# A two-layer hybrid backbone: the first products by column chunks, and the expert sums between the layers moved off TensorE

### What is the reference?

```python
for l in range(DEPTH):                                   # DEPTH = 2
    m = silu(cond) @ w_ada[l] + b_ada[l]                 # six rows of 1024: prompt, and latents
    h = x * (1 + m[1]) + m[0]
    proj = h @ w_in[l]                                   # 1024 x 3584
    mixed = concat(diff_attention, chunk_mlp, hgrn)      # three head groups from proj
    x = layer_norm(ALPHA * x + m[2] * (mixed @ w_out), ln_g[0], ln_b[0])
    h = x * (1 + m[4]) + m[3]
    y = moe_ffn(h)                                       # 16 experts, top 2 of a group:
                                                         # y[token] = w1 * row1 + w2 * row2
    x = layer_norm(ALPHA * x + m[5] * y, ln_g[1], ln_b[1])
```

### Which lines change?

Head: for each of four chunks of 256 columns the shift and scale columns of w_ada, the same columns of x, and the rows of w_in that belong to them are loaded together; TensorE makes the modulation of the chunk, transposes x and multiplies it into five accumulators, one for each tile. Partial sums of the modulation rows stand in four groups of partitions, and a small matrix `group_sum` adds them as they are turned. The loads of constants move from ScalarE to SyncE, behind the chunks and the next two weights, and the parameters of a layer are issued after its gate units.

Between the layers: ScalarE multiplies the first gathered row with its weight, VectorE adds the second; the diagonal matrices and the sums of TensorE stay only in the last layer, with the matrices made after the third expert block. Tile t + 1 is normalised before the gate evacuation of tile t - 1, and the first half of a gate product is issued before the next tile's transposes. Two of the three input weights of the next layer are loaded only after the last gather has landed, and the third as soon as its slot is free. The rows of the last norm are loaded later, and ScalarE's skipped overflow blocks have no wait and no drain.

```diff
-    return l * (144, 128, 176)[j] + (16 + 16 * uses + (16 if j == 2 else 0))
+    return l * (144, 128, 176)[j] + (16 * uses + (16 if j == 2 else 0))
...
-        by_weight = view(12288, 10 * P, "p (a r) -> p a r", a=10)
+        by_weight = prm[:, 0:10 * P].rearrange("p (a r) -> p a r", a=10)
...
+        first_w = [view(6144 + i * SLOT, SLOT, "p (k c) -> p k c", k=KD) for i in range(4)]
+        first_row = view(22528, 4 * W, "p (i c) -> p i c", i=4)
...
+        def first_ada(i, m):
+            return bass.AP(A["w_ada"].tensor, m * D + i * 256, [[6 * D, P], [P * 6 * D, KD], [1, 256]])
+
+        def first_in_block(i, c0):
+            return bass.AP(A["w_in"].tensor, 2 * i * (P * NIN) + c0, [[NIN, P], [P * NIN, 2], [1, 256]])
...
-            for q in range(4):
-                sp.dma_start(s3(slots4[q], 2), ada_piece(0, q)).then_inc(landed4[q], 16)
-            for g in range(4):
-                sp.dma_start(mrow[32 * g:32 * g + 32, :], ada_bias(0, g)).then_inc(bias_in, 16)
+            sp.dma_start(ident, A["cst"][:, C_ID:C_ID + P]).then_inc(ident_in, 16)
+            first = s3(slotA(SLOT_OF[0]))
+            for i in range(4):
+                cs = slice(256 * i, 256 * i + 256)
+                for m in range(2):
+                    sp.dma_start(first_w[i][:, :, m * 256:m * 256 + 256], first_ada(i, m)).then_inc(ada_in[i], 16)
+                sp.dma_start(x[:, :, cs], A["x"].rearrange("(t p) d -> p t d", p=P)[:, :, cs]).then_inc(first_in[i], 16)
+                for h, nm in enumerate(("I", "G")):
+                    sp.dma_start(first[:, 2 * i:2 * i + 2, 256 * h:256 * h + 256],
+                                 first_in_block(i, COLS[nm])).then_inc(first_in[i], 16)
+                if i == 0:
+                    sp.wait_ge(row_zero, 1)
+                    for m in range(2):
+                        sp.dma_start(first_row[0:2, :, m * 256:m * 256 + 256],
+                                     bass.AP(A["b_ada"].tensor, m * D, [[0, 2], [256, 4], [1, 256]])).then_inc(bias_in, 16)
+            sp.sem_inc(landedA[SLOT_OF[0]], 32)
...
-                    elif l == 0:
-                        until(sp, ada_mm, b + 1)
+                    elif l == 0 and b:
                         input_weights(l, b)
+                        if b == 2:
+                            sp.dma_start(cst[:, P:], A["cst"][:, P:]).then_inc(cst_in, 16)
+                            sp.wait_ge(row_ready, 4)
+                            sp.dma_start(lbt, A["lbT"]).then_inc(consts, 16)
+                            sp.dma_start(lamb, bass.AP(A["diff_lambda"].tensor, 0, [[0, P], [1, DEPTH * 256]])
+                                         .rearrange("p (l f d) -> p l f d", l=DEPTH, f=4)).then_inc(lam_in, 16)
+                            sp.dma_start(maskf, A["masks"]).then_inc(consts, 16)
+                            sp.dma_start(rw[:], A["w_router"].rearrange("(k p) e -> p k e", p=P)).then_inc(consts, 16)
+                            sp.dma_start(rbias[:], rows("router_bias", 0, NE)).then_inc(consts, 16)
...
-                    for b in (1, 2, 0):
-                        until(sp, *moe_used(l, NM - NSLOT + SLOT_OF[b]))
-                        input_weights(l + 1, b)
+                    until(sp, *moe_used(l, NM - NSLOT + SLOT_OF[0]))
+                    input_weights(l + 1, 0)
...
+                    until(sp, cmb_in[NT - 1], l * 32 + 32)
+                    for b in (1, 2):
+                        input_weights(l + 1, b)
...
+            def first_rows(i):
+
+                pe.wait_ge(ada_in[i], 32)
+                if i:
+                    pe.wait_ge(first_mod, i)
+                    pe.wait_ge(prompt_evac, 2 * i)
+                for kk in range(2):
+                    for g in range(4):
+                        mm = pe.matmul(bank(5)[32 * g:32 * g + 32, :], condW[:, 4 * kk + g, :], first_w[i][:, 4 * kk + g, :],
+                                       start=kk == 0, stop=kk == 1)
+                mm.then_inc(ada_mm, 1)
+
+            def first_turn(i):
+
+                pe.wait_ge(first_in[i], 48)
+                for kk in range(2):
+                    k = 2 * i + kk
+                    if i:
+                        pe.wait_ge(tr_evac, k - 1)
+                    for t in range(1, NT):
+                        mm = pe.transpose(bank(6 + kk)[:, (t - 1) * P:t * P], x[:, t, k * P:(k + 1) * P], ident)
+                    mm.then_inc(tr_done, 3 if k == KD - 1 else 1)
+
+            def first_columns(i):
+
+                pe.wait_ge(row_ready, i + 1)
+                if i == 0:
+                    pe.wait_ge(sum_ready, 1)
+                for kk in range(2):
+                    for m in range(2):
+                        pe.matmul(bank(5)[:, (2 * kk + m) * 4:(2 * kk + m) * 4 + 4],
+                                  first_row[:, i, m * 256 + kk * P:m * 256 + (kk + 1) * P], group_sum, start=True, stop=True)
+                pe.wait_ge(first_in[i], 48)
+                for kk in range(2):
+                    k = 2 * i + kk
+                    mm = pe.transpose(bank(5)[:, (kk + 1) * P:(kk + 2) * P], x[:, 0, k * P:(k + 1) * P], ident)
+                mm.then_inc(prompt_tr, 1)
+
+            def first_products(k, tiles):
+
+                w = s3(slotA(SLOT_OF[0]))
+                for t in tiles:
+                    if t:
+                        pe.wait_ge(tr_evac, k + 1)
+                    else:
+                        pe.wait_ge(prompt_evac, k + 1)
+                    mm = pe.matmul(bank(t), hT[:, k, t * P:(t + 1) * P], w[:, k, :], start=k == 0, stop=k == KD - 1)
+                    if k == KD - 1:
+                        mm.then_inc(pj_done, 1)
+
+            first_rows(0)
+            first_turn(0)
+            first_columns(0)
+            for i in range(4):
+                first_products(2 * i, range(NT))
+                if i < 3:
+                    first_rows(i + 1)
+                first_products(2 * i + 1, (0, 1, 2))
+                if i < 3:
+                    first_columns(i + 1)
+                    first_turn(i + 1)
+                first_products(2 * i + 1, (3, 4))
...
-                if l == 0:
+                if l:
                     turn_x(0)
-                    pe.wait_ge(ada_ready, 1)
-                    turn_modulation(mrow, 1)
-                else:
-                    for t in range(3):
-                        combine(l - 1, t)
-                    turn_x(0)
-                    combine(l - 1, 3)
-                for t in range(NT):
-                    if t + 1 < NT:
-                        turn_x(t + 1)
-                    gate_unit(t)
-                    if l and t == 0:
-                        combine(l - 1, 4)
+                    landed(0)
+                    for t in range(NT):
+                        bank_free(t)
+                        pe.wait_ge(tr_evac, nth(l, N_TR, 2 * t + 1))
+                        unit_part(t, range(4))
+                        if t + 1 < NT:
+                            turn_x(t + 1)
+                        pe.wait_ge(tr_evac, nth(l, N_TR, 2 * t + 2))
+                        unit_part(t, range(4, KD)).then_inc(pj_done, 1)
...
-            act.dma_start(cst[:], A["cst"]).then_inc(cst_in, 16)
-            act.dma_start(x[:], A["x"].rearrange("(t p) d -> p t d", p=P)).then_inc(x_in, 16)
-            act.dma_start(maskf, A["masks"]).then_inc(consts, 16)
-            act.dma_start(rw[:], A["w_router"].rearrange("(k p) e -> p k e", p=P)).then_inc(consts, 16)
-            act.dma_start(rbias[:], rows("router_bias", 0, NE)).then_inc(consts, 16)
-            act.dma_start(lbt, A["lbT"]).then_inc(consts, 16)
-            act.dma_start(lamb, bass.AP(A["diff_lambda"].tensor, 0, [[0, P], [1, DEPTH * 256]])
-                          .rearrange("p (l f d) -> p l f d", l=DEPTH, f=4)).then_inc(lam_in, 16)
             act.wait_ge(cond_in, 16)
             act.wait_ge(cond_zero, 1)
             act.activation(condW[:, :, 0:2], condT[:], ACT.Silu).then_inc(cond_ready, 1)
+            def scale_first(l, t):
+                act.wait_ge(cmb_in[t], l * 32 + 32)
+                row = expert_rows[t][0]
+                act.activation(row, row, ACT.Copy, scale=wt[:, t, 0:1]).then_inc(row_scaled, 1)
+
+            def last_norm_rows(l):
+                act.wait_ge(*moe_used(l, NM - NSLOT + 3))
+                for m in range(2):
+                    act.dma_start(lnb2[:, m, :], rows(("ln_g", "ln_b")[m], l * 2048 + D, D)).then_inc(ln2_in, 16)
...
-                act.dma_start(ag, rows("attn_norm_g", l * 128, 128)).then_inc(prm_in, 16)
...
+                def parameters():
+                    act.dma_start(ag, rows("attn_norm_g", l * 128, 128)).then_inc(prm_in, 16)
...
+                def first_turned(i):
+
+                    act.wait_ge(first_mod, i + 1)
+                    for kk in range(2):
+                        k = 2 * i + kk
+                        act.wait_ge(tr_done, k + 1)
```

(124 more changed lines are left out.)

27 lines of the change are left out of this document (2 added, 25 removed).

### What did one profiled run look like?

The page is one execution under the profiler, slowest core; times in us unless marked ns, Lnnn a source line. Parts: engine busy times, 40 slices in busy tenths (PEclk is TensorE's granted clock), DMA queues, the critical chain, the costliest instruction groups (busy, mean ns, idle before and its releaser), DMA issues. The chain is left out here.

```text
span 1911.8 us, 23543 instructions
## 1 busy us (share of the span) xinstructions
PE 1699.5 (89%) x8956; PEld 838.9 (44%) x8956; DVE 730.1 (38%) x1138; ACT 370.6 (19%) x689; POOL 301.6 (16%) x397
## 2 busy tenths in 40 slices
PE   2999999978897899999799999997879889998994
PEld 0464454545544333333244545545554443333431
DVE  0015756646556211111051465773664641110105
ACT  1313222124201000000132331222341000000004
POOL 0002235500000000001130121661000000000014
PEclk9999999979997999999999999999899889999997
DMA  9530121264401999999911211115502069998984
GB/s 359 201 129 1 50 91 50 88 256 180 174 22 55 359 397 380 370 395 342 366 67 45 106 45 52 46 50 222 203 11 90 33 229 397 398 394 323 387 302 166
DMA packets 140465, 374.32 MB, mean 196 GB/s; under 512 B 9636, under 2 KB 15780, under 8 KB 133700
## 3 DMA queue, kind: packets, MB, share of 16 engines
q1 hardware_dynamic: 111840, 292.31, 40.6%
q10 hardware_dynamic: 20100, 51.69, 7.4%
q0 software_dynamic: 8416, 28.84, 4.1%
HBM read 339.98 MB, written 32.83 MB: 195 GB/s over the span
## 5 line engine op out<-in xcount | busy, mean ns | idle before, releaser
L899 PE MATMUL psum<-sb_arena 128*32 128x512 f32 (+2 forms) x2160 | 425.1, 599 | 13.9 <-DMA sb_arena<-w_down 7.0
L616 PE MATMUL psum<-sb_wA,sb_arena 128*128 128x512 f32 x800 | 364.0, 603 | 0.7 <-DMA sb_wA<-w_in 0.7
L899 PE MATMUL psum<-sb_wA,sb_arena 128*32 128x512 f32 (+2 forms) x1152 | 288.8, 594 | 8.1 <-DMA sb_arena<-w_up 3.9
L899 PEld LDWEIGHTS psum<-sb_arena 128*32 128x32 f32 (+2 forms) x2160 | 131.2, 121 | 213.6 <-issue 207.2
L616 PEld LDWEIGHTS psum<-sb_wA,sb_arena 128*128 128x128 f32 x800 | 147.1, 191 | 164.0 <-issue 156.8
L1394 DVE TENSOR_TENSOR sb_arena<-sb_arena 128x320 f32<-128x320 f32 (+8 forms) x252 | 171.6, 721 | 12.7 <-POOL sb_arena L1314 3.8
L1560 DVE COPY_PREDICATED sb_arena<-sb_masks,psum 128x640 f32<-128x640 uint8 x128 | 112.4, 878 | 88.5 <-PE psum L689 69.6
L899 PEld LDWEIGHTS psum<-sb_wA,sb_arena 128*32 128x32 f32 (+2 forms) x1152 | 89.2, 124 | 127.4 <-issue 121.9
L607 PE MATMUL psum<-sb_arena,sb_wA 128*128 128x128 f32 (+1 forms) x512 | 140.4, 435 | 0.0
L857 PE MATMUL psum<-sb_wA,sb_arena 128*128 128x512 f32 x320 | 139.3, 593 | 0.0
L1914 DVE COPY sb_arena<-psum 128x1024 f32<-128x1024 f32 x25 | 30.6, 1224 | 261.9 <-PE psum L889 261.9
(11 more groups left out here) (197 smaller groups left out, 1711.7 us busy)
## 6 DMA issues: line engine op xcount, KB each, us to landing
sb_arena<-w_up SPq DMA_DIRECT2D x23, 2048.0 KB, 20.3
sb_arena<-w_down SPq DMA_DIRECT2D x21, 2048.0 KB, 18.8
sb_wA<-w_gate SPq DMA_DIRECT2D x16, 2048.0 KB, 16.2
sb_arena<-w_gate SPq DMA_DIRECT2D x16, 2048.0 KB, 21.6
sb_wA<-w_ada SPq DMA_DIRECT2D x13, 2048.0 KB, 7.9
sb_wA<-w_in SPq DMA_DIRECT2D x12, 2048.0 KB, 12.0
sb_arena<-w_ada SPq DMA_DIRECT2D x11, 2048.0 KB, 8.4
sb_wA<-w_down SPq DMA_DIRECT2D x11, 2048.0 KB, 15.5
```

What stands on the lines that cost most here:

```text
L616: mm = pe.matmul(unit_bank(n), hT[:, k, t * P:(t + 1) * P], w[:, k, :], start=k == 0, stop=k == KD - 1)
L899: mm = pe.matmul(out[r, :], act_T[:, k, r], w[:, k, cs], start=k == 0, stop=k == kn - 1)
```

### What were the times without the change?

| | us |
|---|---|
| median of 3 runs | 1915.61 |
| lowest, highest | 1911.79, 1915.66 |
| the profiled execution: time, span | 1913.61, 1911.8 |
| TensorE busy (PE) | 1699.5 (89%) |
| VectorE busy (DVE) | 730.1 (38%) |
| ScalarE busy (ACT) | 370.6 (19%) |
| GpSimd busy (POOL) | 301.6 (16%) |

### What did the forecast say?

TensorE was taken to bound the kernel (89% busy); gains of 22 us in the head, 14 in the seam and 3.5 at the end sum to 39.5 us, so 1876 us, range 1863 to 1889.

### Faster or slower?

Faster: a run takes 1.6% less time than it did.

The changed kernel takes 1885.7 us (median of 4 runs, 1880.94 to 1887.05) beside 1914.2 us before (median of 4 runs), 28.5 us less. The ratio was put at 0.9844, 95% interval 0.9826 to 0.9861; against the 1915.61 us of the table of before that is 29.9 us. The profiled execution took 1880.94 us, span 1879.1 us, 32.7 us shorter than the profiled one before. It is the fastest of the four, so the profiled pair shows somewhat more than the medians.

What follows compares the result with a forecast made beforehand.

Steps and rivals of the forecast that it cites:

- the two large terms: Head and seam between the layers, where TensorE is not fed: gains of 22 us and about 14 us.
- the term of the end: End: identities made before, so combining starts with the gathers instead of at 1870.9 us; gain 3 to 4 us.
- The head: Head: ScalarE freed of DMA issues, products start on the first chunk; ends near 65 us, gain 22 us.
- two causes: Head: SiLU stands behind ScalarE's DMA issues until 30.7 us; the change also lets products start on the first chunk.
- The start of TensorE: Head: TensorE starts at 7 us, with its work then ending near 65 us.
- TensorE would be the limit: Head: about 8.6 MB in four chunks at 410 GB/s take 21 us, so TensorE, with 35 us of products, limits.
- The seam: Between the layers: first residual near 951 us, first product near 962, end near 1004; gain about 14 us.
- VectorE's longer tile: Seam: VectorE pays 1.2 us more a tile, about 5.9, but TensorE needs 8.1 and sets the pace.
- the held loads: Seam: held-back loads are 4 MB, 11 us behind the last gather, needed only after the gate units.
- The two layers: Stretches between head, seam and end: no term in the forecast sum.
- The rival: Head and seam: chunk waits keep TensorE's clock lower, 70 us of products cost twice, about 1946 us; chance of slower 0.03.
- the 4 us of half clock: Head: some 4 us of half clock counted in TensorE's time to the end near 65 us.

Runs made afterwards that it cites:

- its second trace: The kernel before, run once more with no edit for a second trace: one run, 1908.12 us, span 1906.3 us.

### Why was the prediction right, and where it missed?

Forecast were 1876 us and a gain of 39.5 us. Measured were 1885.7 us, 28.5 us below the median of before; the ratio of 0.9844 (0.9826 to 0.9861) makes it a gain of 1.6%, clear of the noise and short of the 2.1% forecast. The direction held, the time was inside the range of 1863 to 1889 us, and the two large terms held. The miss of about 10 us lies mainly in the term of the end and in the layers, which the sum took as unchanged.

Four stretches are meant below. The head goes from the start to the first product behind the gate units (the products of the five tiles with the first block of w_in). The seam goes from the last expert store of the first layer to the same product of the second. The end goes from the last expert store of the second layer to the end of the kernel. A layer is what lies between. "Over the traces" is a mean over all profiled kernels that leave the stretch as it was: two or three with the old code, three to five with the new.

The main cause of the gain: TensorE gets work in two places where it had none, worth 20.3 us in the head and 13.2 us in the seam. In the head the first gate product needs only the first of four chunks, and starts at 17.4 instead of 48.4 us; between the layers a tile's transposes no longer wait behind the evacuation of the unit before.

- The head, forecast 22 us. Measured 23.3 us in the profiled pair and 20.3 us over seven traces. The prediction named two causes, ScalarE blocked by DMA issues until 30.7 us and products that wait for everything. The first alone is worth nothing: with only the SiLU moved ahead of those issues, the SiLU came at 2.6 us, the first gate product still at 45.9 us, and the kernel took 1.0009 of the time before (0.9997 to 1.002). It is the loads cut by column chunks that pay; an early SiLU is needed for them, as the modulation of the first chunk is made from it. The change also puts the constants behind the chunks, and no run separates the two. The constants are some 1.9 MB, which is under 5 us at the 410 GB/s of the old head (an estimate from the sizes in its DMA rows), of the 31 us by which the first gate product is earlier.
- The start of TensorE was put at 7 us and came at 10.3. The bytes were wrong in this term: the four chunks are 8.4 MB of w_ada, 2.6 MB of x and 2.1 MB of w_in, 13.1 MB and not 8.6, and between 7.5 and 40 us the DMA engines moved 347 to 351 GB/s and not 410. That is about 38 us of loading where 21 were forecast. That TensorE would be the limit held all the same, with less to spare: from the first gate product at 17.35 us to the end of the head at 63.75 it was busy throughout, 46.40 of 46.40 us.
- The seam, forecast 14 us. Measured 15.3 us in the pair, 13.2 over the traces. With the old order of transposes and normalisation put back and the sums left on ScalarE and VectorE, the seam grew by 10.6 us, so most of the gain is the order. What is left, 4.7 us in the pair and 2.7 over the traces, belongs to the sums taken off TensorE, their earlier start and the loads that are held back. The last was tried alone: loading early cost 1.2 us of the seam, because the last expert store then landed after 5.4 instead of 2.6 us. The other two are argued and not shown one by one. That VectorE's longer tile would not set the pace held: a tile took 7.7 us on TensorE, 5.9 us on VectorE. That the held loads are late for nobody held as well.
- The end, forecast 3 to 4 us: this step failed. It said that the sums start with the gathers once the identities (the diagonal matrices of the routing weights) are made before. Measured was next to nothing: the first sum came 12.1 us behind the last expert store, before 12.4, and the end took 53.6 us instead of 53.3 in the pair, 0.4 us less over the traces. The identities had been hiding a second wait of nearly the same length: TensorE itself passes through ten skipped overflow blocks with a drain in each, and comes out 8.4 us after the last of the dummy products (their result is not used) that follow its expert products. With TensorE's drain left out the wait was 6.8 us, held by the gathered rows, and the sums started 1.6 us earlier. Even so the limit of this step was 1.6 us, not 3 to 4, because the gathers start 3.9 us behind the store, and their first rows held TensorE until 6.6 us after that.
- The two layers, forecast unchanged. They took 3.7 and 1.6 us more over the traces. In layer 1 the place of most of it is found. Before, one group of expert products waited 0.7 to 1.3 us for its w_down in all three traces with the old head; with the new head 2.4 to 2.5 us in all five, and the 32 records behind it took 8.6 to 8.8 instead of 7.1 us. First the kernel before, its second trace, then the changed kernel (timeline rows of TensorE):

```profile
787.32 7.09 PE L899 MATMUL psum<-sb_wA,sb_arena 128*64 128x512 f32 x32 [0.66 <-DMA sb_wA<-w_down]
```

```profile
766.71 8.79 PE L978 MATMUL psum<-sb_wA,sb_arena 128*64 128x512 f32 x32 [2.54 <-DMA sb_wA<-w_down]
```

  The longer wait is 1.9 us and the slower records 1.7 us here. The windows of these two stretches, in the same order, show the granted clock as the last column but two:

```profile
787.30:794.40 7.10, 7.08 (x33) 2.70 (x34) 0.78 (x2) 0.00 (x0) 0.00 (x0) 1.00 1.04 387
```

```profile
766.70:775.50 8.80, 8.79 (x33) 3.21 (x34) 0.69 (x1) 0.00 (x0) 0.00 (x0) 0.81 1.05 391
```

  So TensorE was at its lower level of 1.2 GHz for part of the stretch, behind a wait of 2.5 us, and was not behind one of 0.7 us. The Trainium skill, "TensorE: Matmul & The Clock Gate", section "What's actually happening", says that the clock of TensorE follows how busy it has been recently; the two rows above agree, with 0.81 and 1.00. Why that w_down lands later with the new head was not tried and stays open, and so does why this layer took anything from 855.0 to 858.4 us in the five traces that all have the longer wait.
- In layer 2 no fixed place is found, and most of the difference is scatter. The same records took 842.5 us in the changed kernel and 838.3 us when two products, 1.7 us, were put ahead of them; what the granted clock lacks to 1, added up over 84 equal windows, is 34.1 and 30.7 us. The old code scatters alike: 838.3, 838.4 and, in the kernel with only the SiLU moved, 840.7 us, with 28.9, 29.0 and 34.0 us missing to the clock. The 1.6 us between the means are less than either group's own spread, so that the change costs anything here is not shown.
- The rival, that TensorE stays at its lower clock through head and seam and the time is some 1946 us, did not come true, but it came in small. In the head of the changed kernel's profiled run the clock column reads 1.00 throughout, and yet its first 16 records took 3.21 us where the next 16 of the same kind took 1.92. In the four other traces of this head the first ten gate records took 6.1 to 6.3 us instead of 4.56, at a granted clock of 0.66 to 0.73 from 18 to 23 us, and the head ended at 65.5 to 66.7 instead of 63.8 us. So the 63.8 us of the profiled run is the best of five, and the 4 us of half clock in the forecast fit the other four. In the seam the clock was 0.84 (0.91 before), mostly in the first gate unit, whose first 8 records took 6.6 us; the next 16 took 7.0.

### What carries over to other kernels?

Before a wait is taken away, time every other engine that must arrive at the same point: here two waits of some 12 us ended 0.3 us apart, and removing one was worth next to nothing. Where a head waits for loads, count the bytes that stand ahead of the first product, and cut the loads so that it needs few; moving an issue alone was worth nothing here. Before a difference of a few us in a long stretch is explained, collect that stretch from every trace that leaves it alone: the second layer of unchanged code differed by 2.4 us between traces. Put the transposes of the next tile between two halves of the present product, so that no evacuation stands in their way.

### What did the hardware show that was not expected?

- One DMA issue can hold its engine for long: ScalarE's of a load of 8 KB took 21.7 us in the head before, and 25.9 us with the SiLU moved ahead of it; SyncE's issue of 1 MB took 17.2 us there.
- Ten skipped passes through a loop with one drain each kept TensorE for 8.4 us; without the drain it was ready within 6.8 us, when the gathered rows it waited for had landed.
- Loads by chunks of 256 columns ran slower than whole pieces: 347 to 351 GB/s between 7.5 and 40 us in the changed head, where the head before moved 393 to 432 from 5 to 30 us. That the shorter rows are the reason was not tried.
- A wait of 2.5 us on TensorE was followed by 1.7 us of lost time in the 32 records behind it, at a granted clock of 0.81 in that stretch: here a short wait cost two thirds as much again.
